# Two value jobs placed around the first query turns, and one key scaling moved ahead of two token splits, in a hybrid convolution and attention block

## The edit

In the list of the middle part, the values of tiles 12 and 13 no longer follow the last key columns. The job list of the last part, which also assigns the banks, begins with value tile 12, the first two query turns, and value tile 13 in place of the two query turns alone; TensorE and VectorE follow that order. Both value jobs thereby take their banks from the pair 6 and 7 instead of banks 3 and 4. Query turns use banks 4 and 5 in both versions.

On ScalarE, the scaling of row tile 2's keys (`scale_keys(2)`) moves ahead of the splits of token tiles 5 and 6, and `turn_norms(1)` ahead of the split of the last chunk of the convolution's output weights.

```diff
     def values_of(g):
-        return [("v", t) for t in range(GROUP * g, min(GROUP * (g + 1), SEAM))]
+        return [("v", t) for t in range(GROUP * g, GROUP * (g + 1))]
...
-    jobs += [("r_t", 2)] + by_columns(2) + values_of(2) + [("r_t", 3)] + by_columns(3) + values_of(3)
+    jobs += [("r_t", 2)] + by_columns(2) + values_of(2) + [("r_t", 3)] + by_columns(3)
     return jobs
 
 def last_jobs():
-    jobs = [("q_t", 0), ("q_t", 1)]
+    jobs = [("v", SEAM - 2), ("q_t", 0), ("q_t", 1), ("v", SEAM - 1)]
...
         measure(7)
         gates_out(3)
         split_w(CONV_OUT, (1,))
-        for t in (7, 4, 5, 6):
-            split_x(t)
+        split_x(7)
+        split_x(4)
         scale_keys(2)
+        split_x(5)
+        split_x(6)
         split_w(CONV_OUT, (2,))
         split_keys(2)
+        turn_norms(1)
         split_w(CONV_OUT, (3,))
-        turn_norms(1)
         scale_keys(3)
         split_keys(3)
...
-        for t in range(12, SEAM):
-            scale_values(t)
-
+        scale_values(SEAM - 2)
         dve.wait_ge(attn_gate_set, 1)
         dve.wait_ge(masks_step, DISTANCE_STEPS)
         split_query(0)
         split_query(1)
+        scale_values(SEAM - 1)
...
-            for t in range(GROUP * g, min(GROUP * (g + 1), SEAM)):
+            for t in range(GROUP * g, min(GROUP * (g + 1), SEAM - 2)):
                 token_rows("v", t)
...
+        token_rows("v", SEAM - 2)
         turn_query(0)
         turn_query(1)
+        token_rows("v", SEAM - 1)
         for s in range(2):
             for piece in pieces(s):
                 score(s, *piece)
```

## The computation

```python
h = rmsnorm(x, norm_pre_g)
u_c, z_c, q, k, v, z_a, g = split_cols(h @ w_in)     # 1024, 512, 512, 512, 512, 512, 2048 columns
y_c = conv_branch(u_c, z_c, ...)                     # GLU, 31 taps, layernorm, silu, gate, projection
o = diff_attention(q, k, v, lam, lambda_init, subln_g)  # 4 heads, two softmax maps each, 64-token chunks
y_a = (o * silu(z_a)) @ w_attn_proj
gates = sigmoid(g)
mixed = gates[0] * y_c + gates[1] * y_a
x = x + rmsnorm(mixed @ w_out, norm_post_g)
```

## Where the time went without the edit

| | before |
|---|---|
| time, median of 3 runs | 421.05 us (419.37 to 421.18) |
| the profiled execution, its own time | 419.51 us |
| its span on the slowest core (core 5) | 417.7 us |
| spans of the 8 cores | 413.0 to 417.7 us |
| TensorE matmul busy | 395.4 us (95%) |
| VectorE, ScalarE, GpSimd busy | 280.6, 196.5, 63.1 us |
| the chain that ended last, TensorE's share | 75% |
| granted TensorE clock, 8 cores | 0.995 to 0.999 |

### One profiled run, no edit

How to read it: one execution, slowest core, us unless ns; L and a number is a source line. 1 busy time by engine, 2 the same in 40 slices (tenths; PEclk the granted TensorE clock), 3 DMA queues, 4 the chain that set the end, 5 groups by cost and what they waited for, 6 DMA issues and landing times.

```text
span 417.7 us, 5342 instructions; the slowest of 8 cores (413.0 to 417.7 us)
## 1 busy us (share of the span) xinstructions
PE 395.4 (95%) x2007; PEld 333.2 (80%) x2007; DVE 280.6 (67%) x469; ACT 196.5 (47%) x298; POOL 63.1 (15%) x109
## 2 busy tenths in 40 slices
PE   2999999999999989999999999999899999898994
PEld 2999987888887878888888888888688788687783
DVE  2888978999999629647142253187268998987242
ACT  4847846626666552183243342022034985965120
POOL 0020103502105300300120100200110121422000
PEclk9999999999999999999999999999999999999999
DMA  7989936566888694100663503000200510592111
GB/s 184 324 274 332 329 118 182 170 193 186 263 276 269 206 309 141 48 0 2 199 233 123 177 0 102 25 2 0 100 2 13 163 78 10 192 290 71 45 50 50
DMA packets 17969, 59.85 MB, mean 143 GB/s; under 512 B 1932, under 2 KB 2584, under 8 KB 17688
## 3 DMA queue, kind: packets, MB, share of 16 engines
q1 hardware_dynamic: 17224, 58.21, 42.6%
q10 hardware_dynamic: 720, 1.30, 1.3%
HBM read 55.31 MB, written 4.20 MB: 142 GB/s over the span
## 4 chain that ended last, share of the span: by engine, by line
PE 75%; DVE 8%; DMA 7%; issue 5%; ACT 3%; SPq 1%; DVEq 0%; POOLq 0%; POOL 0%; ACTq 0%
PE banks L1690 46%; PE banks L1793 16%; PE banks L1719 4%; PE banks L1905 3%; PE banks L1763 3%; DMA x_raw<-x_cols 2%; PE banks L1925 2%; DVE scores L1308 2%; DMA conv_back<-conv_spill 2%; DMA w_raw<-w_early 2%; DVE conv_out L1217 2%; DMA own_all<-own_first 1%; DVE w_lo L1136 1%; DVE probs L1338 1%; DVE late_lo L1136 1%
## 5 line engine op out<-in xcount | busy, mean ns | idle before, releaser
L1690 PE MATMUL banks<-kv_hi,x_parts 128*128 128x512 f32 x320 | 98.8, 390 | 0.0
L1690 PEld LDWEIGHTS banks<-kv_hi,x_parts 128*128 128x128 f32 x320 | 59.8, 188 | 12.2
L1690 PE MATMUL banks<-kv_lo,x_parts 128*128 128x512 f32 x160 | 62.3, 389 | 0.0
L1793 PE MATMUL banks<-x_parts,kv_hi 128*128 128x512 f32 x192 | 59.5, 391 | 0.0
L1217 DVE SCALAR_TENSOR_TENSOR conv_out<-conv_in,small,conv_out 128x256 f32<-128x256 f32 x120 | 49.0, 477 | 0.0
L1136 DVE TENSOR_TENSOR w_lo<-w_raw,w_hi 128x1024 fp32r<-128x1024 f32 x36 | 43.2, 1219 | 7.1 <-ACT w_hi L728 6.9
L728 ACT CAST w_hi<-w_raw 128x1024 fp32r<-128x1024 f32 x35 | 36.4, 1047 | 23.0 <-DMA w_raw<-w_early 22.9
L1793 PEld LDWEIGHTS banks<-x_parts,kv_hi 128*128 128x128 f32 x192 | 35.7, 188 | 7.5
L1690 PE MATMUL banks<-w_hi,own_hi 128*128 128x512 f32 x96 | 38.2, 398 | 0.7 <-DVE w_lo L1136 0.6
L1690 PE MATMUL banks<-w_hi,own_lo 128*128 128x512 f32 x96 | 37.8, 394 | 0.0
L1690 PE MATMUL banks<-w_lo,own_hi 128*128 128x512 f32 x96 | 37.8, 394 | 0.0
(11 more groups left out here) (180 smaller groups left out, 714.5 us busy)
## 6 DMA issues: line engine op xcount, KB each, us to landing
w_raw<-w_early SPq DMA_DIRECT2D x35, 512.0 KB, 6.8
x_raw<-x_cols SPq DMA_DIRECT2D x16, 512.0 KB, 4.6
late_raw<-w_late SPq DMA_DIRECT2D x12, 512.0 KB, 4.6
kv_raw<-w_early SPq DMA_DIRECT2D x8, 512.0 KB, 15.4
rows_early<-x_rows SPq DMA_DIRECT2D x8, 512.0 KB, 6.1
rows_late<-x_rows SPq DMA_DIRECT2D x8, 512.0 KB, 5.1
b_raw<-w_early SPq DMA_DIRECT2D x4, 512.0 KB, 16.1
gate_spill<-gate_piece SPq DMA_DIRECT2D x4, 512.0 KB, 5.5
```

Of the source, the lines that this page charges most:

```text
L1690: done = nc.tensor.matmul(out, a, w, start=first and part == 0, stop=last and part == 2)
L1793: done = nc.tensor.matmul(out.rearrange("p (a b n) -> p a b n", a=2, b=2), w[:, k, cols], x, start=k == 0 and part == 0, stop=k == KD - 1 ...
```

## Expected

TensorE was taken to bound the kernel, busy 95% of the span. Gains of 1.16 + 1.89 = 3.05 us were to bring 421.05 to about 418.1 us, range 416.4 to 420.4.

## On the chip

Change in run time: -0.97%.

| | before | after |
|---|---|---|
| time, median of 5 runs each | 420.58 us | 416.61 us |
| ratio after to before, 95% interval | | 0.9903 (0.9884 to 0.9923) |
| profiled execution, its own time | 419.51 us | 415.71 us |
| span on the slowest core | 417.7 us (core 5) | 413.9 us (core 6) |
| spans of the 8 cores | 413.0 to 417.7 us | 410.6 to 413.9 us |

The change makes the kernel faster by about 4 us, 0.97%. Busy times are the same within 1 us: nothing became cheaper, TensorE waits less.

What follows compares the result with a forecast made beforehand.

Steps and rivals of the forecast that it cites:

- the sum: The foreseen gains at two idle spots of TensorE, 1.16 + 1.89 = 3.05 us, 0.7%, taken off 421.05 us.
- The pauses at the query turns: TensorE stood 0.94 us for bank 4's drain before the query turns, then 0.95 us for the queries' split; both go.
- The pause for the third row tile's keys: TensorE stood 1.16 us before the keys' transposes until ScalarE had scaled them; with earlier scaling the 1.16 us go.
- The tight meeting with the convolution's taps: VectorE's taps still end at 164.92; TensorE's transposes of the result move from 166.21 to about 165.05 and just fit.
- The way to end slower: If a core's key job comes late, ScalarE stands, splits slip some 4 us, taps end late: about 423.5 us; slower 0.04.

## Afterwards

### Why the prediction was right

The main cause of the measured 4 us is the place of the two value jobs: with them alone moved the kernel took 418.31 us, 0.77% (0.51 to 1.04%) less than the 421.35 us of the kernel before on that chip. With ScalarE's new order alone it took 420.51 us, 0.15% less (0.36% less to 0.06% more). Together that is 0.92%, and the whole change measured 0.97% (0.77 to 1.16%). The predicted range held by little: 416.61 us lies 0.2 us above its lower end of 416.4. Of the 1.5 us between forecast and result, 0.5 us is where the sum began (421.05 us, against 420.58 us over all runs before), and the rest is gain that the sum left out.

- **The pauses at the query turns, foreseen as 0.94 + 0.95 = 1.89 us.** Right, and a little small. Both went, on every core: from the last norms' transpose to the first score 33.26 us in place of 35.45, so 2.19 us. They were two waits and not one: with the values only put into other banks, TensorE no longer stood before the query turns, still stood 0.96 us before the scores, and the stretch took 34.33 us. The missing 0.30 us fit an overlap that each pause breaks: a product of 128x512 takes 0.39 us in the records and starts 0.23 us after the one before it, so by this estimate (the records' ends are modelled) a pause costs about 0.16 us that isn't counted as idle. On that difference, the Trainium skill's page "TensorE: Matmul & The Clock Gate" gives, under "Single matmul latency" for bf16 and "Back-to-back issue gap", formulas by which a lone matmul of 512 columns takes 379 ns at the full clock and the spacing is 216 ns; the products here, of fp32r parts, come near with 390 and 227 ns, while the 131 ns that the second section gives for a stream of weight loads and matmuls is not what these traces show.

- **The pause for the third row tile's keys, foreseen as 1.16 us.** The mechanism was right: ScalarE scaled the keys at 147.74 us, between two splits, and TensorE's wait was gone, on all 16 traced cores with the new order. The 1.16 us were those of one core in one execution. In four traces with the old order it stood only on the 16 cores whose first matmul came later than 8 us, with 0.4 to 1.4 us (0.83 us on average), and on none of the other 16. Late cores tend to be the slowest, so part of it counts: with ScalarE's order alone the kernel gained 0.6 us, not clear of zero by itself.

- **The tight meeting with the convolution's taps, foreseen as just fitting.** Right on the late cores: TensorE's transposes began 0.06 to 0.99 us after the last taps on eight of them, and one, the slowest core of the kernel after, stood 0.17 us for it. TensorE no longer waits for the keys on any traced core, so scaling them still earlier has nothing left to save.

- **What the sum left out: TensorE's clock.** Behind the two pauses (0.94 us, transposes of 0.6 us, 0.95 us) the granted clock fell to 0.50 for about 3.4 us on 3 of 24 traced cores of kernels with both pauses, and on none of the 24 with one or none. It cost such a core 1.6 to 1.7 us: 66.47 to 66.60 us in place of 64.91 from the first score to the attention output's transposes. The core that the prediction was read from kept its clock, so its rows didn't show the price. The mean clocks of single runs do, roughly: a core's mean was 0.995 or less in 47 of 152 core runs before and 30 of 88 with ScalarE's order alone, against 1 of 48 with one pause, 2 of 48 with the values moved, and none of 32 with the whole change; before, the slowest core was such a one in 14 of 19 runs. Such falls are part of what the sum lacks, about 0.5 us: without the core runs of 0.995 or less, the slowest core's span is on average 2.4 us shorter with the values moved, and 3.0 us with them. The exact share isn't shown. With the values in other banks and with the values moved the times gained 2.0 and 3.2 us, where the stretches of the traces give 1.12 and 2.19 us, and these intervals are about 1.2 us wide to either side and hold the smaller numbers too. Nor had either slowest core of the two profiled executions a fall, and their spans still differ by 3.8 us, 0.62 us of it by a chance wait for split weights. That the falls belong to the two pauses the counts do show. The Trainium skill's page "TensorE: Matmul & The Clock Gate" says, in "What's actually happening", that the clock is throttled by default and released by activity; the traces agree in so far as it fell to half right behind a sparse stretch and came back under dense work.

- **The way to end slower, foreseen as ScalarE standing at the scaling for late keys.** Its first step happened, small and where it did no harm: on 4 of 16 traced cores with the new order ScalarE stood 0.1 us or more (0.10, 0.32, 0.81 and 0.92) until TensorE had made the keys. All four had begun early (first matmul at 5.8 to 6.2 us), and their taps ended 2.3 us or more before TensorE wanted the result. The 423.5 us named for it don't come out of its terms: taps that end 4 us later, at 168.92, would hold up transposes wanted at 166.21 by 2.7 us, and with the 1.89 us gained at the query turns that makes about 421.9 us.

In sum: 2.2 us at the query turns on every core, some 0.6 to 0.8 us for the keys where a core began late, and about 0.5 us of clock falls that no longer happen. That is 3.3 to 3.5 us of the 4.1 us by the ratio; the rest is open, and lies within the interval of 3.2 to 4.9 us. The prediction of 418.1 us had the first two and not the third.

### What to carry to other kernels

Where a job on the limiting engine hands its result to other engines and needs it back at once, put an independent job in between; and look at which buffer the job before it holds, since here the bank and the result were two waits, 1.12 and 1.07 us, that had to go separately. Such a pause can cost more than its idle time: here 2.19 us for two pauses of 1.89 us, and at times the clock behind them. Read more than the slowest core of one execution before pricing a wait: a wait may belong to cores that began late, and a price such as a clock fall may show only on another core.

### What was not expected of the hardware

- Two pauses of TensorE of less than 1 us each, with 0.6 us of transposes between them, were at times enough for the clock to fall from 2.4 to 1.2 GHz for about 3.4 us (3 of 24 traced cores). One pause of 0.96 us wasn't, on the 8 traced cores that had it alone.
- Half of the cores begin their first matmul at 8.0 to 9.1 us and the others at 5.8 to 7.0 us, four and four in each of the six traces, and which ones changes from run to run.
- At the end of the span the clock fell to 1.2 GHz on all 48 traced cores, for the last 0.2 to 3.6 us, so a mean clock just below 1.00 doesn't by itself tell of a fall within the work.
